# Light weight blocks loaded in pairs of 2 MB, and a new order of split and light blocks, in a hybrid decoder layer

**Profiler page.** How to read it: one execution, slowest core, us unless ns; L and a number is a source line. 1 busy time by engine, 2 the same in 40 slices (tenths; PEclk the granted TensorE clock), 3 DMA queues, 4 the chain that set the end, 5 groups by cost and what they waited for, 6 DMA issues and landing times.

```text
span 1013.3 us, 13610 instructions; the slowest of 8 cores (987.3 to 1013.3 us)
## 1 busy us (share of the span) xinstructions
PE 871.9 (86%) x5638; PEld 458.2 (45%) x5638; DVE 293.7 (29%) x593; ACT 241.7 (24%) x378; POOL 284.5 (28%) x440
## 2 busy tenths in 40 slices
PE   8899999999999999999998877776677677767685
PEld 6577666666666666666663322222222122212121
DVE  4741545453535144534443303000000000000012
ACT  4133434343424333435343001100000000000000
POOL 2235252535352326252332001222222222210001
PEclk9799999999989888999899887899999988798897
DMA  9999999998999999898989999999999999999998
GB/s 284 340 344 323 325 346 342 312 324 298 327 320 308 347 342 319 295 322 291 325 285 347 344 346 344 348 345 346 349 347 345 345 350 339 349 347 340 345 347 318
DMA packets 32797, 335.84 MB, mean 331 GB/s; under 512 B 3744, under 2 KB 4832, under 8 KB 6112
## 3 DMA queue, kind: packets, MB, share of 16 engines
q1 hardware_dynamic: 32448, 333.92, 96.8%
q10 hardware_dynamic: 288, 1.06, 0.3%
HBM read 329.90 MB, written 5.06 MB: 331 GB/s over the span
## 4 chain that ended last, share of the span: by engine, by line
PE 62%; DMA 34%; DVE 3%; SPq 1%; issue 0%; ACT 0%; DVEq 0%; ACTq 0%
DMA w_raw<-in_weights 34%; PE acc L741 33%; PE grp L752 8%; PE grp L753 7%; PE grp L754 7%; PE turned L773 2%; PE ssd L860 1%; PE ssd L830 1%; PE ssd L850 1%; DVE x L1143 1%; PE ssd L797 0%; DVE w_low L1057 0%; SPq L645 0%; DVE dt_steps L1087 0%; PE ssd L815 0%
## 5 line engine op out<-in xcount | busy, mean ns | idle before, releaser
L752 PE MATMUL grp<-x_pack,w_high 128*128 128x258 f32 x640 | 190.8, 298 | 0.7 <-DVE w_low L1057 0.6
L753 PE MATMUL grp<-x_pack,w_high 128*128 128x258 f32 x640 | 186.4, 291 | 0.0
L754 PE MATMUL grp<-x_pack,w_low 128*128 128x258 f32 x640 | 185.2, 289 | 0.0
L1386 POOL TENSOR_TENSOR w_low<-w_raw,w_high 128x384 fp32r<-128x384 f32 x81 | 108.5, 1347 | 245.0 <-ACT w_high L908 245.0
L741 PE MATMUL acc<-w_raw,x_back 128*50 128x512 f32 x704 | 173.7, 631 | 0.0
L741 PE MATMUL acc<-w_raw,x 128*36 128x512 f32 x448 | 113.6, 654 | 45.2 <-DMA w_raw<-in_weights 45.2
L752 PEld LDWEIGHTS grp<-x_pack,w_high 128*128 128x128 f32 x640 | 127.2, 199 | 30.1 <-issue 25.9
L754 PEld LDWEIGHTS grp<-x_pack,w_low 128*128 128x128 f32 x640 | 128.5, 201 | 0.0
L753 PEld LDWEIGHTS grp<-x_pack,w_high 128*128 128x128 f32 x640 | 128.0, 200 | 0.0
L908 ACT ACTIVATE w_high<-w_raw 128x1024 fp32r<-128x1024 f32 x81 | 85.4, 1066 | 140.2 <-PE grp L754 112.7
L1057 DVE TENSOR_TENSOR w_low<-w_raw,w_high 128x640 fp32r<-128x640 f32 x81 | 74.8, 933 | 94.7 <-ACT w_high L908 93.8
(11 more groups left out here) (219 smaller groups left out, 794.1 us busy)
## 6 DMA issues: line engine op xcount, KB each, us to landing
w_raw<-in_weights SPq DMA_DIRECT2D x160, 1024.0 KB, 9.7
w_raw<-in_weights SPq DMA_DIRECT2D x23, 4096.0 KB, 26.9
w_more<-in_weights SPq DMA_DIRECT2D x8, 4096.0 KB, 26.8
w_more<-in_weights SPq DMA_DIRECT2D x3, 2816.0 KB, 26.7
w_raw<-in_weights SPq DMA_DIRECT2D x4, 2048.0 KB, 22.0
w_more<-in_weights SPq DMA_DIRECT2D x6, 1024.0 KB, 17.0
state_s<-in_state SPq DMA_DIRECT2D x1, 2048.0 KB, 15.2
w_more<-in_weights SPq DMA_DIRECT2D x1, 2048.0 KB, 23.5
```

The lines of the kernel that those rows point to most:

```text
L752: pe.matmul(out, whi[:, SPLITS[s] % HIGHS, c], x_pack[:, k, 0, :], start=first, stop=False)
L753: pe.matmul(out, whi[:, SPLITS[s] % HIGHS, c], x_pack[:, k, 1, :], start=False, stop=False)
L754: ins = pe.matmul(out, wlo[:, place_of(s), c], x_pack[:, k, 0, :], start=False, stop=last)
L1386: pool.tensor_tensor(wlo[:, place_of(s), part], raw[:, place_of(s), part], whi[:, SPLITS[s] % HIGHS, part].bitcast(F32), ALU.subtract).the ...
```

**Old kernel.**

| | before |
|---|---|
| measured, median of 3 | 1007.7 us (1007.67 to 1010.69) |
| the profiled execution | 1015.1 us, span 1013.3 us on core 7 |
| spans in that execution | cores 0 to 3: 987.3 to 992.0 us; cores 4 to 7: 1008.1 to 1013.3 us |
| mean granted TensorE clock | cores 0 to 3: 0.946; cores 4 to 7: 0.912 |
| TensorE busy, core 7 | 871.9 us (86%) |
| DMA, core 7 | 335.84 MB, mean 331 GB/s, main queue busy 96.8% |
| loads of weights | 160 of 1 MB, 31 of 4 MB, 15 others of 2 MB or more or of 1 MB to other places |

**Reference program.**

```python
def layer(x, s_ssm, s_conv, s_pool, s_ffn, start_pos, lw):
    proj = x @ w_in                      # 2048 x 16448
    z, xbc, dt_raw, pool_in, gate_raw = jnp.split(proj, IN_SPLITS, axis=-1)
    xbc, new_conv = causal_dwconv(xbc, s_conv, conv_w, conv_b)
    xs, bm, cm = jnp.split(jax.nn.silu(xbc), ...)
    dt = jax.nn.softplus(dt_raw + dt_bias)
    y, new_ssm = ssd_scan(xs, dt, -jnp.exp(a_log), bm, cm, s_ssm)
    y = gated_rmsnorm(y + d_skip * xs, z, norm_w)
    y_a = y @ w_br                       # 4096 x 2048
    y_b, new_pool = pool_mix(pool_in, s_pool, start_pos, w_pool, pool_scale)
    g_a, g_b = jnp.split(jax.nn.sigmoid(gate_raw + b_gate), 2, axis=-1)
    mix = (g_a * y_a + g_b * y_b) @ w_out
    x1 = layer_norm(ALPHA * x + mix, ln1_g, ln1_b)
    h, new_ffn = causal_dwconv(x1 @ w_up, s_ffn, fconv_w, fconv_b)   # 2048 x 11008
    hg, hv = jnp.split(h, 2, axis=-1)
    x2 = layer_norm(ALPHA * x1 + (jax.nn.silu(hg) * hv) @ w_down, ln2_g, ln2_b)
    return x2, new_ssm, new_conv, new_pool, new_ffn
```

**Patch.** From load 26 on, two neighbouring light blocks of the same slab of weights, the first at an even part of it, are fetched by one load of 2 MB, at any two neighbouring places of the ring. The pair's load waits until both places are free, and the steps of both blocks wait for that one load. The number of light blocks between two split blocks is made even: where it was three each time, it now goes two, four, two, four, with some twos more. The first 26 loads, the spare places and everything from block 165 on stay as they were.

```diff
@@ -62,6 +62,7 @@
 RING = 9
 BY_DVE = 640
 AHEAD = 4
+PAIRS_FROM = 26
 LEAD = 4
@@ -118,7 +119,7 @@
 for _n, _b in enumerate(_split[BARE:]):
-    _upto = 2 * (_n + 1) if _n < DENSE else 2 * DENSE + (len(_light) - 2 * DENSE) * (_n + 1 - DENSE) // _spread
+    _upto = 2 * (_n + 1) if _n < DENSE else 2 * DENSE + 2 * ((len(_light) // 2 - DENSE) * (_n + 1 - DENSE) // _spread)
     BLOCKS.extend(_light[_done:_upto])
     BLOCKS.append(_b)
@@ -181,8 +182,16 @@
 JOINED = BLOCKS.index(_plain)
 _spare = JOINED - SPARE - 3
-for _at in range(JOINED):
-    _load([_at], _at % RING if _at < _spare else RING + _at - _spare if _at < _spare + SPARE else (_at - SPARE) % RING)
+_at, _turn = 0, 0
+while _at < JOINED:
+    if _spare <= _at < _spare + SPARE:
+        _load([_at], RING + _at - _spare)
+        _at += 1
+        continue
+    _two = PAIRS_FROM <= _at < _spare - 1 and WHERE[BLOCKS[_at]][0] == WHERE[BLOCKS[_at + 1]][0] and WHERE[BLOCKS[_at]][1] % 2 == 0 and _turn % RING < RING - 1
+    _load([_at, _at + 1][:1 + _two], _turn % RING)
+    _turn += 1 + _two
+    _at += 1 + _two
```

**After the run.** Run time stayed within half a per cent, up by 0.47%.

| | before | changed |
|---|---|---|
| median of 6 runs each | 1007.7 us | 1013.3 us |
| ratio of the two | | 1.0047, 95% interval 1.0029 to 1.0065 |
| profiled execution, span of the slowest core | 1013.3 us | 1010.3 us |
| loads of 1 MB in the ring, and of 2 MB | 160 and 4 | 74 and 47 |

The kernel is slower by about 0.5%. In two of the six executions of the changed kernel (1035.7 and 1067.0 us, left out of the ratio) and in the profiled one of the kernel before, some of cores 4 to 7 ran at a lower clock and ended later than the rest, so the two profiled spans can't be set against each other. In the profiled execution of the changed kernel all eight cores end between 1005.8 and 1010.3 us. So cores at full clock are compared stage by stage, and the kernel before was profiled again.

The account below looks back on a forecast made before the run. The prediction took TensorE to bound the first stage and the transfers the rest. A loss of 3 us from the uneven order, less 1 us given back by the transfers, made +2 us; it forecast 1009.5 us, range 1002 to 1019.

Parts of the forecast that it names:

- the limit: In the stage that the change touches, TensorE bounds, busy 399.4 of 400 us; behind it, from 528 us, the transfers bound.
- the range: Whole kernel: the predicted time lies between 1002 and 1019 us.
- the terms of the sum: First stage: 3 us lost in gaps by the uneven order, less 1 us given back by the transfers: +2 us.
- the likeliest case: Whole kernel: time within 0.3% of before, chance 0.43; slower had 0.37, faster 0.2.
- Larger loads give back 1 us: First stage: 2 MB loads might raise the DMA rate from 337 towards 347 GB/s, worth 0 to 2 us, taken as 1.
- the later issue of a pair: First stage: a pair is issued one block later, 1.7 or 6 us; nine blocks, some 27 us, cover most.
- Two light blocks between split ones leave the other engines less room: First stage: 3.4 us of light blocks between split ones costs about 0.1 us in each of some 30 gaps, 3 us.
- the term for the uneven order: First stage: the loss of about 0.1 us in each of some 30 gaps between split blocks, 3 us.
- The other side: First stage: TensorE's busy time hides waits for weights, so the DMA sets the pace; 6 us off, 1001.5 us.

**Why the prediction was partly right: the limit and the range held, the terms of the sum and the likeliest case did not.**

The change costs 5 us in the first comparison (1007.7 to 1013.3 us in the medians, ratio 1.0047) and 9 us on the chip of the experiments (994.8 to 1004.2 us, 1.0099). Most of it comes from an instruction order on ScalarE that the new order of blocks brings about, and not from the loads: with the new order and single loads the kernel took 1001.7 us, and with two of ScalarE's instructions swapped there 994.8 us. (A split block is one whose weights the other engines first part into a high and a low part, a light block is used as it is, and a slab is the run of blocks whose products TensorE sums together.)

- *TensorE bounds the first stage, the transfers bound the rest.* Right. In the kernel before, TensorE on cores at full clock was busy for 399.4 of 400 us, and after the first 34 us (the chain has one DMA of 25 us at 8.35 us) it waited for no load of weights until 527 to 530 us. What was added ahead of that point came out at the end: with the new order and single loads TensorE came 6.9 us later to the 4 MB loads of the later stage than with the waits repaired (535.3 against 528.5 us, mean of eight cores), and the kernel took 6.9 us more.
- *Larger loads give back 1 us, since TensorE is full; the later issue of a pair is mostly covered.* TensorE was covered indeed and waited for no load, but the sign was wrong, since the DMA was not. In the old order, where 29 pairs are found, pairs alone took the kernel from 994.8 to 996.7 us (ratio 1.0014, 1.0005 to 1.0024). In the new order 43 pairs cost about 3 us: 1.0033 with them and 0.9999 without, the ScalarE order repaired in both. From 90 to 130 us the eight cores of these last two moved 336 GB/s on average without pairs and 312 with them, which is 24 GB/s x 40 us = 1 MB, or 3 us at 337 GB/s. In that stretch the first pairs are issued: the sync engine, which issues the loads, waited up to 8.8 us for free places where it had waited up to 6.5, and on one core the DMA fell to 188 GB/s for 5 us. From 130 to 300 us the pairs were ahead, 339 GB/s against 336, and won back about 1.5 us (3 GB/s x 170 us at 337 GB/s). A byte not moved in the first stage has to be moved in the later one, which is all DMA. The 1.5 us that remain match what the mean core lost between these two profiled executions (span 993.0 us with pairs, 991.5 without); that the medians of the slowest core lie 3.3 us apart, and not 1.5, is not explained. Nor is it shown how much of the slow stretch is the pairs' own wait for two places: the 2 MB load of the state, which is sent behind 32 loads and therefore behind later blocks, goes out at 112 us instead of 104, and its place was not changed by itself.
- *Two light blocks between split ones leave the other engines less room: 0.1 us in each of some 30 gaps, 3 us.* The term that was mis-sized, and its mechanism was another. The cost is not spread over the gaps; it is a wait of about 0.88 us once in each of eight groups of x columns, 7 us. ScalarE's program had the copy of a light slab's sums ahead of the rounding of a split block's next step (1.08 us, the making of its high part); in the new order both belong to the same step and the rounding comes first. TensorE, whose next instructions turn that slab and read the copy, sits idle for 0.88 us. With the new order these waits came to 7.5 us on a core, before to 0.6. With the copy put ahead of the rounding, and nothing else changed in the kernel with the new order and single loads, the time fell from 1001.7 to 994.8 us, the time of the kernel before. That is the main cause, 6.9 us of the 9.4 us that the whole change cost on that chip.
- *+2 us, 1009.5 us, likeliest within 0.3%.* (The sum gives 1009.7.) The measured 1013.3 us lies inside the range of 1002 to 1019 us, but the move was 0.47% (0.29 to 0.65%), beyond 0.3%: so the case called likeliest missed. By the runs of the experiments the sum was too low by 4 us in the term for the uneven order (7 for 3) and by some 4 us in the pairs (a cost of 3 for a gain of 1), which gives the 9 to 10 us seen there; in the first comparison only half of that came out. So it is the width of the range that held the result, and not the sum: neither of its two terms had the right size.
- *The other side: hidden waits for weights, 1001.5 us.* It did not come. With pairs the DMA moved at most 340 GB/s from 130 to 300 us on any core, and TensorE waited for no load in the first stage, before or after.

The Trainium skill, "PSUM — Partial Sum Buffer", section "Engine vs sequencer instructions", states that the queues of ScalarE, VectorE and GpSimd are strict FIFO. The trace agrees: the slab that the copy reads had been finished four steps earlier, the rounding ran from 154.12 us, and the copy still started only at 155.07, behind it. With the two swapped in the program the copy started first (151.87 and 152.34 us).

The Trainium skill, "DMA: Bandwidth & Descriptors", section "Bandwidth", says to batch transfers to 1 MiB or more. The loads were at that size already, and no run here shows a gain of the kernel from 2 MB.

In the first comparison the loss was half of that in the experiments, and why stays open. There the later stage ran at 341 GB/s with the change, in the experiments at 346. Of the executions of the kernel before behind 1007.7 us no spans of single cores are at hand. In its profiled one cores 0 to 3 ended at 987 to 992 us with 347 GB/s in the later stage, as in the experiments, and only cores 4 to 7 at 1008 to 1013 us. If the others were like it, the first ratio understates the change; this was not tested.

**What to carry to other kernels.**

When work is placed by steps on engines that run their instructions in order, a new order of the blocks moves every stage that hangs on a step. List each engine's instructions before and after, and look for a short one on which the bounding engine waits that has come to stand behind a long one on which nobody waits yet: here a rounding of 1 us, in the way eight times, cost 7 us, and one swap gave it back. A larger load into a ring that the consumer frees block by block is issued only when its last place is free. Here the consumer bounded the stage, so this won nothing, and the DMA moved less while the first pairs were issued, which the later stage, bound by the DMA, had to pay: about 3 us for 43 pairs.

**What the runs showed of the hardware.**

A stall of 0.88 us stands in the chain as "issue", with no releaser named; the copy that it waited for ended 0.1 us ahead of the turn, and only ScalarE's own timeline shows the cause. The same program took 1007.7 us in the first comparison and 994.8 us on the chip of the experiments, and the changed kernel's later stage ran at 341 and at 346 GB/s in them, so ratios were taken only within each of the two.
